# Output projections of a two-layer diffusion step: token tiles of y held stationary, rows of the output matrix moving

**Profile.** How to read it: one execution, slowest core, us unless ns; L and a number is a source line. 1 busy time by engine, 2 the same in 40 slices (tenths; PEclk the granted TensorE clock), 3 DMA queues, 4 the chain that set the end, 5 groups by cost and what they waited for, 6 DMA issues and landing times.

```text
span 2192.7 us, 29553 instructions
## 1 busy us (share of the span) xinstructions
PE 2069.9 (94%) x12407; PEld 2004.2 (91%) x12407; DVE 1057.6 (48%) x1618; ACT 646.7 (29%) x748; POOL 146.3 (7%) x128
## 2 busy tenths in 40 slices
PE   5999998999979988689999999999999999989997
PEld 4999998999979987689999999999999999879997
DVE  4688876453541266753433434343343434552144
ACT  5577773112241343221111111111111211123242
POOL 0032232000000012000000000000000000000001
PEclk8999999999989998899999999999999999999999
DMA  9211215351251444131221222213122220451246
GB/s 359 73 61 43 69 56 130 129 196 42 75 189 39 134 144 144 37 98 41 70 70 31 91 52 88 56 32 102 38 78 65 77 66 20 92 202 51 68 149 187
DMA packets 211837, 205.23 MB, mean 94 GB/s; under 512 B 11331, under 2 KB 191243, under 8 KB 210563
## 3 DMA queue, kind: packets, MB, share of 16 engines
q1 hardware_dynamic: 207538, 191.02, 28.3%
q0 software_dynamic: 3680, 12.29, 1.6%
q10 hardware_dynamic: 496, 0.17, 0.0%
HBM read 168.01 MB, written 35.29 MB: 93 GB/s over the span
## 4 chain that ended last, share of the span: by engine, by line
PE 73%; issue 9%; DVE 7%; POOL 4%; ACT 4%; DMA 3%; SPq 0%; ACTq 0%; POOLq 0%; DVEq 0%
PE psum_groups L126 44%; PE psum_groups L1738 8%; PE psum_groups L147 7%; PE psum_groups L1719 3%; PE psum_extra L1710 2%; PE psum_groups L1721 2%; POOL tanh_then_state L452 2%; DMA w_raw<-in_w_in_e 1%; PE psum_groups L798 1%; POOL mixed_y L457 1%; DVE w_lo L111 1%; PE psum_groups L788 1%; PE psum_groups L1679 1%; ACT w_hi L107 1%; PE psum_extra L812 1%
## 5 line engine op out<-in xcount | busy, mean ns | idle before, releaser
L126 PE MATMUL psum_groups<-h_hi,w_hi 128*128 128x384 f32 x2280 | 532.8, 346 | 34.0 <-DVE h_hi L1336 17.6
L126 PE MATMUL psum_groups<-h_lo,w_hi 128*128 128x384 f32 x2280 | 514.8, 338 | 0.0
L126 PE MATMUL psum_groups<-h_hi,w_lo 128*128 128x384 f32 x2088 | 482.0, 339 | 0.0
L126 PEld LDWEIGHTS psum_groups<-h_hi,w_hi 128*128 128x128 f32 x2280 | 412.3, 191 | 45.0 <-issue 34.1
L126 PEld LDWEIGHTS psum_groups<-h_lo,w_hi 128*128 128x128 f32 x2280 | 411.0, 189 | 0.0
L126 PEld LDWEIGHTS psum_groups<-h_hi,w_lo 128*128 128x128 f32 x2088 | 378.5, 190 | 0.0
L111 DVE TENSOR_TENSOR w_lo<-w_raw,w_hi 128x1024 fp32r<-128x1024 f32 x161 | 218.6, 1358 | 320.4 <-ACT w_hi L107 307.2
L107 ACT ACTIVATE w_hi<-w_raw 128x1024 fp32r<-128x1024 f32 x161 | 170.1, 1056 | 306.6 <-PE psum_groups L126 144.2
L1988 DVE SCALAR_TENSOR_TENSOR state<-state,head_decay,psum_extra 128x257 f32<-128x257 f32 x112 | 54.0, 482 | 295.3 <-PE psum_groups L1721 288.8
L1738 PE MATMUL psum_groups<-w_hi,h_hi 128*128 128x256 f32 x576 | 165.0, 287 | 17.0 <-DVE w_lo L111 15.5
L1738 PE MATMUL psum_groups<-w_lo,h_hi 128*128 128x256 f32 x576 | 163.0, 283 | 0.0
(11 more groups left out here) (293 smaller groups left out, 2524.5 us busy)
## 6 DMA issues: line engine op xcount, KB each, us to landing
w_raw<-in_w_in_o SPq DMA_DIRECT2D x65, 512.0 KB, 4.5
w_raw<-in_w_in_e SPq DMA_DIRECT2D x32, 512.0 KB, 4.1
w_mod_rest<-in_w_mod SPq DMA_DIRECT2D x4, 4096.0 KB, 14.4
w_raw<-in_w_out_e SPq DMA_DIRECT2D x32, 512.0 KB, 4.3
w_raw<-in_w_out_o SPq DMA_DIRECT2D x32, 512.0 KB, 4.0
y_scratch<-mixed_y POOLq DMA_DIRECT2D x16, 576.0 KB, 3.8
h_hi<-y_scratch SPq DMA_DIRECT2D x8, 1152.0 KB, 9.1
h_lo<-y_scratch SPq DMA_DIRECT2D x8, 1152.0 KB, 16.3
```

What stands on the lines that cost most here:

```text
L126: ins = pe.matmul(PS[:, group, j, 0:JW], w[:, slot, k * P:(k + 1) * P], h(k0 + k)[:, j * JW:(j + 1) * JW], start=start and k == 0 and m == ...
```

**Old kernel.**

- time, median of 3 runs: 2193.17 us (2190.08 to 2193.71)
- the profiled execution's own time: 2194.22 us
- its span in the profile: 2192.7 us
- PE busy: 2069.9 us (94%)
- DVE busy: 1057.6 us (48%)
- ACT busy: 646.7 us (29%)
- POOL busy: 146.3 us (7%)
- granted PE clock, mean of the span: 0.975
- DMA, mean over the span: 94 GB/s

**Task.**

```python
def run_trunk(x, cond, ...):
    for l in range(DEPTH):                                  # DEPTH = 2
        shift, scale, gate = ada_mod(cond, w_mod[l], b_mod[l])
        h = rms_norm(x, g_pre[l]) * (1.0 + scale) + shift
        if l % 2 == 0:
            y, s = mixer_ab(h, ...)    # RG-LRU and Fourier: y (tokens x 2048) @ w_out (2048 x 1024)
        else:
            y, Cj, nj, mj = mixer_c(h, ...)   # mLSTM: y (tokens x 2048) @ w_out (2048 x 1024)
        x = x + gate * rms_norm(y, g_post[l])
    return x, ...
```

**Patch.** Both output stages are turned round. A tile of 128 tokens of y (nine tiles, 16 blocks of 128 channels each) is stationary, and 512 columns of the output matrix move. Each half of the matrix (512 columns, hi and lo parts) is held in SBUF; the nine token tiles go through the first half, then through the second, so every token tile is loaded and split twice, in four pieces of four channel blocks. The first two token tiles are worked side by side, and their products begin with the channels that are ready first. Norms are taken along rows by ACT's accumulation; the gate is spread to rows by PE once a layer; the residual x lies in rows. In layer 0 the new x is turned to channels by a product with a diagonal matrix of the inverse deviations, eight 128x128 products a tile. The spill of x in the setup goes, the next layer's gate and q products move behind the last token tile, and the final transposes go. Loads and splits of the first pieces move into the end of the stage before.

```diff
-    x_dram = nc.dram_tensor("x_scratch", (KC, P, T), F32).ap()
+    x_dram = nc.dram_tensor("x_scratch", (T, D), F32).ap()
...
+    WO = [sb(f"w_out_half_{b}", [P, KC, 2, 2 * DH], F32R, at=[(zone, h_at)[b]]) for b in range(2)]
+    WORAW = [sb(f"w_out_raw_{b}", [P, KC, 2, 2 * DH], at=[(zone, h_at)[b]]) for b in range(2)]
...
+    def y_load(sp, l, n, c):
+        src = y_dram[4 * c:4 * c + 4].rearrange("k p t -> p k t")[:, :, n % NT * P:(n % NT + 1) * P]
+        sp.dma_start(y_raw_at(n, c), src).then_inc(y_in[n % 2][c], 16)
+    def y_split_hi(act, l, n, c):
+        act.wait_ge(y_in[n % 2][c], Y_BASE[n % 2][c] + 16 * (NT * l + n // 2 + 1))
+        act.activation(y_hi_at(l, n, c), y_raw_at(n, c), ACT.Copy).then_inc(yo_hi, 1)
+    def y_split_lo(eng, l, n, c):
+        eng.wait_ge(yo_hi, 4 * NS * l + y_order(n, c) + 1)
+        first = n < 2 and c == 0
+        eng.tensor_tensor(y_lo_at(l, n, c), y_raw_at(n, c), y_hi_at(l, n, c).bitcast(F32), ALU.subtract
+                          ).then_inc(first_lo if first else yo_lo, 1)
...
+    def wo_load(sp, l, b, c):
+        src = (a["w_out_e"], a["w_out_o"])[l][0].rearrange("(k p) n -> p k n", p=P)[:, 2 * c:2 * c + 2, b * DH:(b + 1) * DH]
+        sp.dma_start(WORAW[b][:, c, 1].rearrange("p (k n) -> p k n", k=2), src).then_inc(rows_in[c], 16)
+    def wo_split_hi(act, l, b, c):
+        act.wait_ge(rows_in[c], 16 * (2 * l + b + 2))
+        act.activation(WO[b][:, c, 0], WORAW[b][:, c, 1], ACT.Copy).then_inc(wo_hi, 1)
+    def wo_split_lo(eng, l, b, c):
+        eng.wait_ge(wo_hi, KC * (2 * l + b) + c + 1)
+        first = b == 0 and c < 4
+        eng.tensor_tensor(WO[b][:, c, 1], WORAW[b][:, c, 1], WO[b][:, c, 0].bitcast(F32), ALU.subtract
+                          ).then_inc(first_lo if first else wo_lo, 1)
...
-            sp.wait_ge(xT_dve, 5)
-            sp.wait_ge(xT_act, 4)
-            sp.dma_start(x_dram.rearrange("k p t -> p k t"), XT[:]).then_inc(x_spilled, 16)
...
-            for slot in range(2):
-                w_load(sp, 2 * KC, slot, out_tile(a["w_out_e"][0], slot, 0))
+            sp.wait_ge(mod_part, 4)
+            for c in range(4):
+                wo_load(sp, 0, 0, c)
             projected(sp, 2 * KC - 1, 1)
-            for n in range(KC):
-                sp.wait_ge(*((lru_y_out, 16 * KC) if n < KC // 2 else (y_out, 16 * (2 * n - KC + 2))))
-                load_y(sp, n, 0)
+            sp.wait_ge(lru_y_out, 16 * KC)
+            for c in range(2):
+                for n in range(2):
+                    y_load(sp, 0, n, c)
+            sp.wait_ge(y_out, 16 * 4)
+            for n in range(2):
+                y_load(sp, 0, n, 2)
+            sp.wait_ge(y_ready, KC)
+            wo_load(sp, 0, 0, 4)
+            sp.wait_ge(y_out, 16 * KC)
+            wo_load(sp, 0, 0, 5)
+            for n in range(2):
+                y_load(sp, 0, n, 3)
+            for c in range(6, KC):
+                wo_load(sp, 0, 0, c)
...
+            for c in range(4):
+                wo_split_lo(pool, 0, 0, c)
+            for n in range(2):
+                y_split_lo(pool, 0, n, 0)
             store_y(KC - 1)
...
+    def outputs(l, next_tiles):
+        SEQ = 4 * KC
+        def bank(n):
+            return PS[:, 0, n % 3, :]
...
+            for n in range(NS):
+                t = n - NT
+                for c in range(4):
+                    if n + 2 < NS - 1:
+                        used(sp, l, n, c)
+                        y_load(sp, l, n + 2, c)
+                    elif n + 2 == NS - 1:
+                        sp.wait_ge(x_pool, NT * l + 2 * c + 1)
+                        y_load(sp, l, n + 2, c)
+                    if c == 1 and t >= 1:
+                        store_x(t - 1)
+                if n < KC:
+                    wo_load(sp, l, 1, n)
+                if t in (-2, -1):
+                    load_residual(t + 2)
+                if 1 <= t < NT - 1:
+                    load_residual(t + 1)
+                if n == NS - 2 and next_tiles:
+                    used(sp, l, n, 3)
+                    w_load(sp, *at_seq(SEQ), next_tiles[0])
+                    w_load(sp, *at_seq(SEQ + 1), next_tiles[1])
+            store_x(NT - 1)
...
+            def products(n, k):
+                b, c = n // NT, k // 4
+                if k % 4 == 0 and (n >= 2 or c):
+                    y_split(pe, l, n, c)
+                y_hi, y_lo = y_hi_at(l, n, c)[:, k % 4, :], y_lo_at(l, n, c)[:, k % 4, :]
+                w = [WO[b][:, k // 2, part, k % 2 * DH:(k % 2 + 1) * DH] for part in range(2)]
+                for m, (y, part) in enumerate(((y_hi, 0), (y_lo, 0), (y_hi, 1))):
+                    ins = pe.matmul(bank(n), y, w[part], start=k == 0 and m == 0, stop=k == 2 * KC - 1 and m == 2)
+                if k % 4 == 3:
+                    ins.then_inc(y_used, 1)
+            def turn(t):
+                pe.wait_ge(diag_ready, t + 1)
+                for k in range(KC):
+                    ins = pe.matmul(h_view(t)[:, k, :], XR[:, t % 2, k * P:(k + 1) * P], DIAG[:],
+                                    start=True, stop=True, skip_group_check=True)
+                ins.then_inc(x_turned, 1)
+            if l:
+                pe.wait_ge(mlstm_evacuated, 8 * H)
+            pe.wait_ge(first_lo, 10 if l else 6)
+            for k in range(2 * KC):
+                if k == 4 and l:
+                    pe.wait_ge(first_lo, 12)
+                if k >= KC and k % 2 == 0:
+                    wo_split(pe, l, 0, k // 2)
+                for n in range(2):
+                    products(n, k)
+            for n in range(2, NS):
+                t = n - NT
+                if 3 <= n < NT + 3:
+                    pe.wait_ge(half_out, NT * l + n - 2)
+                elif n >= NT + 3:
+                    pe.wait_ge(scaled, 2 * (NT * l + t - 2))
+                for k in range(2 * KC):
+                    if n == NT and k % 2 == 0:
+                        wo_split(pe, l, 1, k // 2)
+                    products(n, k)
+                    if k == 11 and l == 0 and t >= 1:
+                        turn(t - 1)
+                if n == 2:
+                    spread_gain()
+            if next_tiles:
+                def gates_part(g):
+                    return project_group(pe, *at_seq(SEQ), PS[:, 1, g, 0:JW], g, h2hi, h2lo)
+                def q_part(g):
+                    return project_group(pe, *at_seq(SEQ + 1), PS[:, 0, g, 0:JW], g, h2hi, h2lo)
+                pe.wait_ge(h2_lo, 3)
+                pe.wait_ge(scaled, 2 * NT - 4)
+                q_part(0)
+                pe.wait_ge(h2_lo, NT - 1)
+                gates_part(0)
+                turn(NT - 1)
+                pe.wait_ge(scaled, 2 * NT)
+                q_part(1)
+                gates_part(1)
+                pe.wait_ge(h2_lo, NT)
+                gates_part(2).then_inc(w_used, 1)
+                q_part(2).then_inc(w_used, 1)
...
+            def first_half(t):
+                used(act, l, t, 3)
+                act.activation(out_half(t), bank(t), ACT.Copy)
+                if t:
+                    act.wait_ge(half_out, NT * l + t)
+                act.activation(OUTB[:], bank(t), ACT.Square, accum_out=SSA[:, t:t + 1]).then_inc(half_out, 1)
+            def second_half(t):
+                used(act, l, NT + t, 3)
+                act.wait_ge(*((x_ready, NT * l + t) if t else (half_out, NT * (l + 1))))
+                act.activation(OUTB[:], bank(NT + t), ACT.Square, accum_out=SSB[:, t:t + 1]).then_inc(square_sum, 1)
+                if t == 0:
+                    act.wait_ge(mean_ready, l + 1)
+                act.wait_ge(square_sum, NT * l + t + 1)
+                act.activation(YSTD[:, t:t + 1], SSB[:, t:t + 1], ACT.Sqrt, scale=1.0 / D, bias=SSA[:, t:t + 1]).then_inc(y_std, 1)
+            def square_x(t):
+                act.wait_ge(x_pool, t + 1)
+                act.wait_ge(x_ready, t + 1)
+                if t >= 2:
+                    act.wait_ge(h2_lo, t - 1)
+                act.activation(turned_at(t), XR[:, t % 2, :].rearrange("p (b n) -> p b n", b=2), ACT.Square,
+                               accum_out=SSX[:, t:t + 1]).then_inc(x_sum, 1)
+                act.wait_ge(x_sum, t + 1)
+                act.activation(XSTD[:, t:t + 1], SSX[:, t:t + 1], ACT.Sqrt, scale=1.0 / D, bias=EPSB[:]).then_inc(x_std, 1)
...
+            def second_half(t):
+                x = XR[:, t % 2, :]
+                g = gain(t)
+                if t == 0:
+                    dve.wait_ge(gain_ready, l + 1)
+                dve.wait_ge(y_std, NT * l + t + 1)
+                dve.reciprocal(YSTD[:, t:t + 1], YSTD[:, t:t + 1]).then_inc(y_rstd, 1)
+                dve.wait_ge(y_rstd, NT * l + t + 1)
+                dve.scalar_tensor_tensor(out_half(t), out_half(t), YSTD[:, t:t + 1], g[:, 0:DH],
+                                         ALU.mult, ALU.mult).then_inc(scaled, 1)
+                dve.scalar_tensor_tensor(OUTB[:], bank(NT + t), YSTD[:, t:t + 1], g[:, DH:D],
```

(256 more changed lines are left out.)

449 lines of the change are left out of this document (40 added, 409 removed).

**Outcome.** New time over old: 0.9777, so faster.

The changed kernel takes 2144.52 us (median of 4 runs, 2142.8 to 2146.14) against 2193.44 us before: a ratio of 0.9777 (95% interval 0.976 to 0.9794), about 49 us less. The profiled execution has a span of 2142.3 us, 50.4 us less than the profile before.

A forecast was written before the change was run, and what follows sets the result against it. PE was taken to bound both output stages in their middle, with waits before and behind. Gains of 30 us in layer 0 and 21 in layer 1, together 51, gave 2142 us, between 2120 and 2174 with 8 chances in 10.

The forecast's parts named there:

- The early start: Layer 0's output stage: products start at 607 us on channels already stored; the last y store had run to 614.5.
- Layer 0's end: Layer 0's output stage: from 607, 198 + 17 + 4 + 25 + 5 us end it at 856, 30 us gained.
- The price of a product: Output stages: 15.6 ns fixed per product, so one of 512 columns takes 229 ns, a layer 198 us instead of 202.
- Turning and stalls: Layer 0's output stage: 72 turning products at 0.24 us each add 17 us, stalls add 5 us.
- the later stages shift with it: Stages after layer 0's output stage: they move earlier with the 30 us gained there; no loss was forecast.
- Layer 1: Layer 1's output stage: products from 1957 to 2162 us, then a tail of about 10: end at 2172, 21 us gained.
- The rival: Output stages: y's 256 KB pieces load one after another, 4.3 us each, adding some 220 us, about 2360; given little chance.

**Why the prediction was right, and where its parts were off.**

Predicted 2142 us (2120 to 2174), measured 2144.5. The mechanism is right: PE's gaps went. That the total came within 3 us is in part luck. Layer 0's stage gained 35.1 us instead of the 30 forecast and layer 1's 23.2 instead of 21, and 7.9 us were lost between them, where nothing was forecast.

- **The main cause.** Turning the output stages round made PE wait less and run at a higher clock, not work less. In layer 0's old output stage the norm work of VectorE, ACT and GpSimd stood in PE's way twice: PE waited for the norm's own sums, roots and next h (14.5 us), and for the splits of weight tiles that stood behind norm work on the same in-order engines (6.0 us). With that norm work cut to a few columns in the old kernel, each wait kept, the time fell from 2189.9 to 2161.2 us, and the granted clock of that stretch rose from 0.91 to 1.00. The new order keeps the norm work, but PE has a resident matrix and whole token tiles ahead of it. From PE's last Fourier product to the stage's last product it took 287.4 us before (603.4 to 890.7) and 247.9 after (607.7 to 855.6). Of this, PE's waits fell from 34.4 us (13.9 at the start, 20.5 between the groups) to 3.0. PE's work even rose: before, 1,296 products of 175.6 ns are 227.6 us, with about 7 us of sums; after, 864 of 231.1 ns, 144 of 175.6 ns, nine turns and the gains make 243 us. Some 18 us before and 2 after are left by this estimate. Most of that is the lower clock: 0.91 and 0.85 were granted between 759 and 887 us before, 1.00 in the middle of the stage after.
- **The early start.** The prediction let PE start on channels already stored, at 607 us; it started at 607.7, the last y store beside it, where the old kernel had waited 13.9 us. When PE was made to wait for all pieces, the kernel lost 31 us of its 49. This figure and the 28.7 us of the norm work do not add up to parts of the gain: each was measured with the rest of its own kernel in place.
- **Layer 0's end.** The forecast added products, turns, gains, gate and q products and stalls up to an end at 856 us; the last q product ended at 855.6. But it set this against 886.5 as the old stage's end, which is where the chain of waits leaves PE, at the last product of the gates. The old stage's last q product ended at 890.7, so 35.1 us were gained instead of 30.
- **The price of a product.** All of the 15.6 ns above 384 columns at 2.4 GHz was taken as fixed: 229 ns for 512 columns, 198 us a layer. Measured were 231.1 ns and 199.7 us. With 512 split into two of 256 (119.4 ns each), 256, 384 and 512 columns lie nearly on one line, 7.6 ns and 0.437 ns a column. So wide products give 2.6 us a layer, not 4.
- **Turning and stalls.** A turn was put at 1.9 us; a tile with one takes 12.70 us and 48 products alone 11.09, so it adds 1.6, 14.5 us for nine instead of 17. Of 5 us of stalls 3 came as waits; with products at a lower clock at the start it was about 5.
- **The step that failed: "the later stages shift with it".** The stretch from layer 0's output stage to the end of mLSTM took 7.9 us more, and the end of the Fourier stage 8.7 us more. The prediction named the new loads and starts but not what GpSimd's early splits do to VectorE beside them. Two additions of 128x1024 in the last Fourier group took 10.0 us, from 581.5 to 591.6. GpSimd's four splits ran from 579.9 to 589.3; the first addition took 8.88 us and ended 1.1 us after the last split, about the 1.2 us that it takes alone. With the splits moved to ACT as plain copies the two took 2.36 us again, and the kernel 2130.6 us. So about 12 us of the possible gain were given back here; by the traces 8.4 us at the end of the Fourier stage and 5.0 in the mLSTM stretch. Of the other 2.9 us of that stretch, 1.7 lie in eight products of the last mLSTM step that ran at a granted clock of 0.55 even without the splits, against 1.00 before; 1.2 were not traced. The Trainium skill, "SBUF — State Buffer", section "Who interferes with whom", says that a VectorE instruction with two SBUF inputs contends with a GpSimd instruction that reads SBUF; the two additions have two such inputs, and the trace agrees, 10.0 us beside the splits and 2.36 without.
- **Layer 1.** 205 us of products were predicted and 203.4 measured, a tail of 10 us and 7.9 measured. From mLSTM's last transposes to the end 23.2 us were gained, 2 more than the 21 forecast; the 7.9 were lost ahead of them. Up to the last product 13.2 us were gained: by an estimate from the two chains, 5 us of waits and lower clock at the start, 9 us of sums, spreads and transposes between the old products and 2.6 from wide products, less 3.6 for the gains. The other 10 us are the tail, for one tile of 128 tokens instead of a group of 384. No run took these parts of layer 1 away one by one.
- **The rival.** Slow pieces of y would have cost some 220 us. The 256 KB pieces landed in 2.9 us (median), a tile ahead of their use, and behind the start PE waited for none.

**What to carry to other kernels.**

Read what stands ahead of PE's next operand on each in-order engine: where weights are split between norm instructions, and the next products wait for the norm's result, PE pays for the norm, even with those engines half idle. Here it paid a second time in its granted clock, 0.85 to 0.91 in that stretch. Holding the reused operand resident, and keeping a tile of the other ahead, can be worth more than making the products cheaper. When work is moved to an idle engine to start early, look at what that engine shares with the one on the critical path: the splits placed on GpSimd here cost about 12 us although GpSimd was 7% busy. And a chain of waits shows where it leaves an engine, not where that engine's work ends: here 4.2 us of products lay behind.

**What the runs showed of the hardware that was not expected.**

- Four GpSimd splits that followed each other without a gap held up a VectorE addition with two SBUF operands until the last of them had ended: it took 8.88 us instead of 1.2. In the mLSTM stage VectorE got in sooner: an out_gate product that takes 1.35 us alone took 3.48 us and ended 1.2 us after the first of GpSimd's splits, while the next ones, of 128x512, took 2.37 us each instead of 1.3. No run shows what decides between the two.
- A lower clock came with that wait. After it PE's granted clock was 0.60 from 601.2 to 607.7 us, and 32 products of 128 columns took 6.28 us; in the run without the splits the stretch had 1.00 and they took 3.81 us. PE had waited 7.4 us for VectorE just before, and in that wait the mean was already 0.65. A wait does not always do it: after one of 3.16 us in the last mLSTM step the clock was 1.00 in the kernel before and 0.55 in the run without the splits.
- A product's time is nearly 7.6 ns and 0.437 ns a column (256, 384, 512 columns: 119.4, 175.6, 231.1 ns) at a granted clock of 1.00. The Trainium skill, "TensorE: Matmul & The Clock Gate", section "Wait — 56ns, not 53.3ns?", gives N / 2.4 GHz and about 2.5 ns; for 512 columns that would be 215.8 ns, and these three rows are above it, so the measurement decides for products of this type with a weight load each.
